# Sixteen half products of the LRU half of the output projection, placed otherwise in the attention steps of an encoder layer

## What was changed

The rule that says how many quarters a step carries is replaced. Before, two quarters ran at query tiles 1 and 2 of each sequence of a head (head 0: the long sequence alone) and two more in each of the last two steps. Now one quarter runs in each of four steps of every five from step 5 to step 84, and in the fifth step of each group ScalarE copies the finished half out. Steps 85 to 95 carry none. The stores of the last three halves move from behind the loop over the steps into it.

```diff
+        FIRST_FILL, HALF_STEPS = 5, 5
+
         def fill_count(n):
 
-            blk, head, u, qt = STEPS[n]
-            if n >= NSTEP - 2:
-                return 2
-            if head == 0:
-                return 2 if u and qt in (1, 2) else 0
-            return 2 if qt in (1, 2) else 0
+            return int(n >= FIRST_FILL and (n - FIRST_FILL) % HALF_STEPS < LC and n < FIRST_FILL + HALF_STEPS * IN_STEPS)
...
         def half_out_at(n):
 
-            blk, head, u, qt = STEPS[n]
-            return u and qt == 5 if head == 0 else qt == (5 if u else 3)
+            return FIRST_FILL <= n < FIRST_FILL + HALF_STEPS * IN_STEPS and (n - FIRST_FILL) % HALF_STEPS == LC
...
             load_x_again(0)
-            store_hp(IN_STEPS - 3)
             store_o(0, HEADS // 2 - 1)
...
             load_hp(1)
-            store_hp(IN_STEPS - 2)
             load_mix(1)
             load_o(2)
-            store_hp(IN_STEPS - 1)
             store_o(1, HEADS // 2 - 1)
...
-            half_out(IN_STEPS - 1)
```

## The computation

```python
z = einsum('bsd,dc->bsc', rms_norm(x), w_in)           # q, k, v, g_att, xr, g_lru
# differential attention, 8 heads, two score maps per head:
s = einsum('bqhcd,bkhcd->bhcqk', q, k) + bias[None, :, None]
pr = softmax(s, axis=-1)
w = pr[:, :, 0] - lam * pr[:, :, 1]
o_att = rms_norm(einsum('bhqk,bkhe->bqhe', w, v), sub_norm)
o_lru = rg_lru_branch(xr, ...)
mix = concatenate([o_att * silu(g_att), o_lru * silu(g_lru)], axis=-1)
h = h + einsum('bsc,cd->bsd', mix, w_out)               # the LRU half: mix[:, 512:] @ w_out[512:]
e = einsum('bsp,pd->bsd', p, w_ple) * sigmoid(h @ w_pg)
y = h + rms_norm(e, g_ple)
```

## Baseline

| | |
|---|---|
| median of 3 runs | 1018.02 us |
| profiled execution, its own time | 1017.48 us |
| its span in the profile | 1015.7 us |
| granted TensorE clock, mean | 0.998 of full speed |
| TensorE (PE) busy in the span | 986.6 us, 97% |
| VectorE (DVE) busy | 676.8 us, 67% |
| ScalarE (ACT) busy | 637.7 us, 63% |
| GpSimd (POOL) busy | 483.8 us, 48% |
| the quarters of half products in attention (L2458, first pass) | start between 458.8 and 744.6 us |

### Profiler output for the unedited kernel

One profiled execution on the slowest core, in us unless ns is written; L12 is line 12 of the kernel. 1 busy time (PEld: TensorE's weight loads), 2 busy tenths in 40 slices (PEclk: granted clock), 3 DMA queues, 4 the chain that ended last, 5 costly groups with the idle time before them and its releaser, 6 DMA issues.

```text
span 1015.7 us, 15666 instructions
## 1 busy us (share of the span) xinstructions
PE 986.6 (97%) x5714; PEld 781.4 (77%) x5714; DVE 676.8 (67%) x1122; ACT 637.7 (63%) x1051; POOL 483.8 (48%) x396
## 2 busy tenths in 40 slices
PE   8999999999999999999999999999998999999996
PEld 7867777777788888878777777777777888888885
DVE  5745958493583350479999999999958664444444
ACT  6748485845642131569999999999947553444442
POOL 1163243626557550155677677666641116554451
PEclk9999999999999999999999999999999999999999
DMA  9751543323255536849878478353258672122222
GB/s 341 274 153 37 176 150 104 120 83 134 63 168 166 168 101 181 242 127 220 222 205 201 106 200 208 84 156 126 60 178 306 211 260 94 56 80 91 76 76 80
DMA packets 107308, 154.55 MB, mean 152 GB/s; under 512 B 10328, under 2 KB 69592, under 8 KB 107096
## 3 DMA queue, kind: packets, MB, share of 16 engines
q1 hardware_dynamic: 107088, 153.55, 50.2%
q10 hardware_dynamic: 144, 0.00, 0.0%
HBM read 104.17 MB, written 46.20 MB: 148 GB/s over the span
## 4 chain that ended last, share of the span: by engine, by line
PE 73%; DVE 15%; issue 7%; DMA 2%; ACT 2%; SPq 1%; POOL 0%; DVEq 0%; ACTq 0%; POOLq 0%
DVE E_ L1925 10%; PE b_ps L2234 6%; PE b_ps L2372 6%; PE b_ps L2374 6%; PE b_ps L2373 6%; PE b_ps L2236 6%; PE b_ps L2235 6%; PE o_ps L2429 3%; PE s_ps L2385 3%; PE w_ps L2346 3%; PE uT_ps L2309 2%; PE left_ps L2563 2%; PE left_ps L2560 2%; PE left_ps L2562 2%; DVE ratio L1934 2%
## 5 line engine op out<-in xcount | busy, mean ns | idle before, releaser
L1925 DVE CUSTOM_DVE_ANT_0 E_<-s_ps,bias 128x1024 f32<-128x1024 f32 (+1 forms) x184 | 188.2, 1057 | 10.0 <-PE s_ps L2385 9.8
L1398 ACT ACTIVATE E_<-E_,nmax 128x1024 f32<-128x1024 f32 (+1 forms) x184 | 186.5, 1018 | 13.2 <-DVE nmax L1925 13.2
L1097 POOL TENSOR_TENSOR E_<-E_,ratio 128x576 f32<-128x576 f32 (+3 forms) x92 | 84.7, 920 | 92.6 <-DVE E_ L1941 92.6
L1100 POOL TENSOR_TENSOR E_<-E_ 128x576 f32<-128x576 f32 (+3 forms) x92 | 103.7, 1127 | 7.2
L2236 PE MATMUL b_ps<-u_hi,wA_lo 128*128 128x512 f32 x256 | 99.8, 390 | 0.0
L2385 PE MATMUL s_ps<-KL,QL 128*128 128x512 f32 x256 | 88.6, 430 | 8.2 <-DVE nmax L1925 8.0
L1413 ACT ACTIVATE WT<-w_ps 128x1024 f32<-128x1024 f32 (+1 forms) x96 | 83.5, 870 | 5.9 <-PE w_ps L2346 5.5
L2234 PE MATMUL b_ps<-u_hi,wA_hi 128*128 128x512 f32 x216 | 85.6, 396 | 0.0
L2346 PE MATMUL w_ps<-ident,E_ 128*128 128x128 f32 x624 | 83.5, 273 | 2.1 <-ACT WT L1413 2.0
L2346 PEld LDWEIGHTS w_ps<-ident,E_ 128*128 128x128 f32 x624 | 72.5, 140 | 15.2 <-issue 6.3
L2235 PE MATMUL b_ps<-u_lo,wA_hi 128*128 128x512 f32 x216 | 84.1, 389 | 0.0
(11 more groups left out here) (347 smaller groups left out, 2585.5 us busy)
## 6 DMA issues: line engine op xcount, KB each, us to landing
QL<-qk_t SPq DMA_DIRECT2D x32, 256.0 KB, 7.2
KL<-qk_t SPq DMA_DIRECT2D x32, 256.0 KB, 8.6
bias<-line_d SPq DMA_DIRECT2D x8, 960.0 KB, 11.7
x_sb<-in_x SPq DMA_DIRECT2D x12, 512.0 KB, 9.2
z_ch<-z_stage SPq DMA_DIRECT2D x24, 256.0 KB, 2.4
qk_t<-qh SPq DMA_DIRECT2D x24, 256.0 KB, 2.3
qk_t<-ql SPq DMA_DIRECT2D x24, 256.0 KB, 2.8
mf<-mix_t SPq DMA_DIRECT2D x24, 256.0 KB, 5.3
```

Source lines behind the costliest of these rows:

```text
L1100: gp.tensor_tensor(one, one, two, ALU.add).then_inc(w_gp, 1)
L1398: act.activation(e, e, ACT.Exp, bias=nmax[:, n % 5, c:c + 1], scale=-1.0, accum_out=sums[:, n % 5, c:c + 1]).then_inc(e_done, 1)
L1925: dve.tensor_tensor_reduce(weights_at(n)[:, c, 0:n_tok], s_ps[:, c, 0:n_tok], b[:, ::-1], -1.0, 3e38, ALU.add, ALU.min, nmax[:, n % 5, c:c ...
```

## A guess before measuring

In attention the bound changes within every head: VectorE paces most of it, TensorE the long sequence's last tiles and the next head's first step. +14.7 − 2.8 = +11.9 us gave about 1030 us, between 1019 and 1037.

## Timing with the edit

Change in run time: +1.7%.

| | before | after |
|---|---|---|
| median of the runs timed together | 1017.96 us | 1034.9 us (1033.15 to 1037.5, 5 runs) |
| ratio to before | | 1.0171, 95% interval 1.0152 to 1.0189 |
| profiled execution, its own time | 1017.48 us | 1037.5 us |
| its span | 1015.7 us | 1035.7 us |

The account below looks back on a forecast made before the run.

Parts of the forecast that it names:

- two terms: Attention: +14.7 us for quarters moved into steps TensorE paces; its end: −2.8 us for four quarters leaving the last two steps.
- The pace changes hands within a head, and quarters taken from steps where VectorE paces give nothing back: Attention, tiles 1 and 2, mostly where VectorE paces (busy 9.79 us of 10): taking quarters away there gives nothing back.
- The strongest rival of the forecast: Attention: VectorE paces everywhere, spread quarters fit, only 2.8 us at the end count: 1015.2 us; faster by over 0.2%: 0.10.
- Quarters in the steps that TensorE paces lengthen the head: Long tiles 4 to 7 and next head's first step: each quarter takes about 0.7 us, 19.6 us at most over seven heads.
- The forecast's reason: Attention: the scores have one PSUM tile for each map, so TensorE cannot work ahead to hide a quarter's 0.7 us.
- 28 quarters, 75% of their time on the path, 14.7 us: Tiles 4 to 7 and next head's first step: four quarters for seven heads, some three quarters of 19.6 us counted.
- the allowance for slack: Edges of the stretch TensorE paces still have slack, so some three quarters of 19.6 us count, 14.7 us.
- The four quarters that leave the last two steps give 2.8 us back: End of attention: four quarters of the last two steps lie on the chain and leave it, 2.8 us back.
- ScalarE's copies and the stores only move: ScalarE's copies of finished halves and the stores change place only; the prediction gave them nothing.

## Review

### Why the prediction was right in its direction and short in its size

The forecast was 1030 us, between 1019 and 1037; measured were 1034.9. Its two terms were +14.7 us in attention and −2.8 us at its end; both were too favourable to the change, by 2.65 and 2.8 us. The cause of the loss is the one that it named: quarters of the half products, three matmuls each, moved into steps where TensorE sets the pace, and seven heads of attention became 17.35 us longer.

- *The pace changes hands within a head, and quarters taken from steps where VectorE paces give nothing back.* Shown. With two of three matmuls left out of the 31 quarters in those steps (long tiles 0 to 2, short tiles 1 to 3) the seven heads took 283.30 us against 283.37, and the kernel 1036.8 us. The Trainium skill, in "Perfetto Trace Analysis", section "Optimization Strategy", says that a kernel can have several regimes in which the most contended engine differs, and that performance may gain from interleaving them; no run here tries that. The trace agrees that they differ: from 640 to 650 us VectorE was busy 9.79 us of 10 and TensorE 8.83, from 660 to 670 us 9.12 and 9.59. The kernel before had 60 of its 64 quarters in VectorE's steps and four at the end; the change put 33 into TensorE's. The strongest rival of the forecast, that VectorE paces everywhere and the quarters fit into its time (1015.2 us), is ruled out by the measured time and by the next point.
- *Quarters in the steps that TensorE paces lengthen the head.* Shown, and the main cause: with two of three matmuls left out of the 33 quarters of long tiles 3 to 7 and short tile 0 instead, the kernel took 1024.0 us, with 13.6 of the 17.35 us in attention back. One head grew by 1.86 to 2.14 us with four such quarters and by 2.54 to 2.84 with five, 0.69 us for each less a slack of about 0.78 for each head. The forecast's reason, that TensorE cannot work ahead because the scores have one PSUM tile for each map, fits its waits for VectorE's maxima, 10.4 us in attention before and 18.7 after; no run gave it more room.
- *28 quarters, 75% of their time on the path, 14.7 us.* Too small. Tile 3 of the long sequence, with its 32 value products, belongs to the stretch that TensorE paces: in the changed kernel the chain enters TensorE there, and in the kernel before only at tile 5. That makes 33 quarters and 17.35 us; the allowance for slack, 25% of the cost, was about right (5.4 of 22.8 us).
- *The four quarters that leave the last two steps give 2.8 us back.* This is the step that failed. They lay on the chain, but a second chain ended at nearly the same time: GpSimd's power `rso`, the scale of the heads (1.66 us), and VectorE's normalised heads `O_n` (2.83 us). Before, the heads were ready at 745.51 us and the last quarter ended at 745.74, so TensorE went on to their transposes without a wait; with the quarters gone, twelve matmuls or 2.76 us, it waits 2.71 us for them, so that by this difference under 0.1 us could come back. With four quarters put back there on top of the change the kernel took 1034.79 us, the time of the change. In two of the three profiles without these quarters the products behind the wait ran partly at half clock and took 0.9 and 1.5 us longer; the medians, 1034.79 us with the quarters and 1034.9 without, do not show such a loss.
- *ScalarE's copies and the stores only move.* Bounded, not shown: with the 33 quarters thinned and copies and stores left as the change has them, 3.7 us of attention stayed lost; the matmuls that were left cost some of that, and no run set the copies back alone.

In the profiles the two terms turned out as +17.35 us and nothing, against 16.9 us between the medians. The profiled span with the change, 20.0 us longer, holds 1.25 us more that lie ahead of the first quarter that moved, and 1.58 us at the end of attention, where the 32 value products took 3.50 us instead of 1.97. What is open: the share of ScalarE's copies in the 3.7 us named above, and where the 1.25 us come from.

### What to carry to other kernels

Work that fills gaps is placed by the step in which the other engine paces, not evenly: an even spread of the same 64 quarters cost 16.9 us, because what is lost in the six steps of twelve where TensorE paces is not taken back where VectorE paces. The mean busy share hides this, with 97% for TensorE before and 96% after; what decides is which engine waits for which, by stretches of a few steps. And before work is taken off the end of a chain, look when the second chain into the same instruction ends: it bounds what can come back. Here that was under 0.1 us of 2.8.

### What the runs showed of the hardware

The granted clock fell behind the wait of TensorE for the normalised heads `O_n` at the end of attention. Busy time from 760 to 770 us (length, then TensorE, its weight loads, VectorE, ScalarE, GpSimd, granted clock, DMA, GB/s) in the changed kernel, and then in the one with four more quarters at the end:

```profile
760.00:770.00 10.00, 7.29 (x64) 6.24 (x63) 5.55 (x5) 2.83 (x4) 4.92 (x4) 0.83 0.16 52
```

```profile
760.00:770.00 10.00, 10.00 (x87) 8.09 (x85) 5.58 (x5) 2.87 (x4) 5.00 (x4) 1.00 0.17 52
```

After 2.71 us of waiting, part of that stretch ran at the lower of the two levels (1.2 GHz of 2.4): read by single microseconds, the granted clock was 0.50 from 765 to 768 us. The 32 value products took 3.50 us instead of 1.97, a loss of 1.5 us. Filled with quarters, the stretch kept 1.00. At the same place a wait of 2.70 us in the kernel with 33 thin quarters brought the fall too (2.87 us for the products), but one of 2.69 us in the kernel with 31 thin quarters left the clock at 1.00 and the products at 1.97. So such a wait can bring the fall and need not. The Trainium skill, in "TensorE: Matmul & The Clock Gate", section "Part 1: The HAM clock gate (the "warmup" mystery)", has the array go to the lower level when it has been idle and back when it has been busy; the traces here agree with both levels, a granted clock of 0.50 and of 1.00, and the wait of 2.69 us shows that not every idle stretch of this length brings the fall.
